# Neighbourhood attention: value products with the values stationary, two heads on the column halves of the array

### What does this kernel compute?

```python
def row_step(args):
    r, q_r = args
    r0 = jnp.clip(r - kh // 2, 0, rows - kh)
    k_band = lax.dynamic_slice_in_dim(kg, r0, kh, axis=1)
    v_band = lax.dynamic_slice_in_dim(vg, r0, kh, axis=1)
    ...
    s_win = jnp.einsum('bqhd,bywhd->bhqyw', q_r, k_band).astype(jnp.float32) + bias[None].astype(jnp.float32)
    s_win = jnp.where(col_in[:, None, :], s_win, -jnp.inf)
    s_ctx = jnp.einsum('bqhd,bchd->bhqc', q_r, kc).astype(jnp.float32)
    s = jnp.concatenate([s_win.reshape(B, H, GRID_W, kh * GRID_W), s_ctx], axis=-1)
    pr = jax.nn.softmax(s, axis=-1).astype(v.dtype)
    p_win = pr[..., :kh * GRID_W].reshape(B, H, GRID_W, kh, GRID_W)
    p_ctx = pr[..., kh * GRID_W:]
    return (jnp.einsum('bhqyw,bywhd->bqhd', p_win, v_band)
            + jnp.einsum('bhqc,bchd->bqhd', p_ctx, vc))
```

### Which lines change?

The value products take the values as the stationary side (64 columns of one head) and the turned probabilities as the moving side (128 queries). The two heads of a pair go to the two column halves of the array, so their outputs are 64 partitions each of one [128, 128] PSUM tile, which holds head columns by queries. It is produced once for two steps instead of once a step. VectorE copies it to a new tile `ot`, TensorE turns it back, and VectorE multiplies it with the reciprocal sums of both heads at once. The scores of the next query tile move ahead of the value products in TensorE's order, the output's place in PSUM moves from columns 0 to 64 to columns 384 to 512 of its bank, and the store of a pair's output goes behind the next pair's first step.

```diff
+        self.ot = t("ot", [P, P])
...
             if pair:
-                SP.wait_ge(*self.valued(16 * pair - 1))
+                SP.wait_ge(*self.valued(8 * pair - 1))
...
-        def values(n):
-            pair, h, t, t0, nt, _ = self.step(n)
-            z = n % 2
-            if n % 16 == 0:
+        def values(m):
+            pair, _, t, t0, nt, _ = self.step(2 * m)
+            if m % 8 == 0:
                 PE.wait_ge(*self.value(2 * pair + 1))
-            PE.wait_ge(*self.copied_s(n))
-            PE.wait_ge(*self.copied_v(n))
+            PE.wait_ge(*self.copied_s(2 * m + 1))
+            PE.wait_ge(*self.copied_v(2 * m + 1))
             keys = [NCTX + t0 + j for j in range(4)] + [0, 1] + ([NCTX + t0 + 4] if nt == 5 else [])
             for j, kt in enumerate(keys):
-                last = PE.matmul(self.out(), self.wt[:, z, j * P:(j + 1) * P], self.v[:, kt, 64 * h:64 * h + 64], start=j == 0, stop=j == len(keys) - 1)
+                for h in range(2):
+                    last = PE.matmul(self.out()[64 * h:64 * h + 64], self.v[:, kt, 64 * h:64 * h + 64], self.wt[:, h, j * P:(j + 1) * P],
+                                     start=j == 0, stop=j == len(keys) - 1, tile_position=(0, 64 * h))
             last.then_inc(*self.valued.inc())
+
+        def outputs(m):
+            PE.wait_ge(*self.o_moved(m))
+            PE.transpose(self.out(), self.ot[:], self.ident[:]).then_inc(*self.o_turned.inc())
         yield -1.5
         scores(0)
         for n in range(self.STEPS):
             yield n
             PE.wait_ge(*self.exped(n))
             if n:
                 PE.wait_ge(*self.copied_s(n - 1))
-                PE.wait_ge(*self.o_copied(n - 1))
+                PE.wait_ge(*self.copied_v(n - 1))
+            if n % 2 == 0 and n:
+                outputs(n // 2 - 1)
+            if n % 2 and n > 1:
+                PE.wait_ge(*self.o_copied(n // 2 - 1))
             for j in range(2 + self.step(n)[4]):
                 last = PE.transpose(ps[:, bank + 4 + j // 4, j % 4 * P:j % 4 * P + P], self.sc[:, n % 2, j * P:(j + 1) * P], self.ident[:])
             last.then_inc(*self.turned.inc())
-            yield n + 0.5
-            values(n)
             if n % 2 == 0 and n + 2 < self.STEPS:
-                yield n + 0.8
+                yield n + 0.6
                 scores(n + 2)
+            if n % 2:
+                yield n + 0.5
+                values(n // 2)
+        yield self.STEPS
+        outputs(self.STEPS // 2 - 1)

     def out(self):

-        return self.ps[:, self.bank + 5, 0:64]
+        return self.ps[:, self.bank + 5, 384:512]
...
+        def moved(m):
+            V.wait_ge(*self.valued(m))
+            V.tensor_copy(self.ot[:], self.out()).then_inc(*self.o_moved.inc())
+
+        def output(m):
+            pair, _, t, *_ = self.step(2 * m)
+            V.wait_ge(*self.o_turned(m))
+            V.wait_ge(*self.inverted(2 * m + 1))
+            if m % 8 == 0 and pair:
                 V.wait_ge(*self.stored(pair - 1))
-            V.tensor_scalar(self.o[:, t, 64 * h:64 * h + 64], self.out(), self.rs[:, z:z + 1], None, ALU.mult).then_inc(*self.o_copied.inc())
+            two = lambda x: x.rearrange("p (h d) -> p h d", h=2)
+            V.tensor_tensor(two(self.o[:, t]), two(self.out()), bc(self.rs[:].unsqueeze(2), [P, 2, 64]), ALU.mult).then_inc(*self.o_copied.inc())
...
             V.tensor_copy(self.wt[:, z, 512:nk], ps[:, bank + 5, 0:nk - 512]).then_inc(*self.copied_v.inc())
+            if n % 2 == 0 and n:
+                output(n // 2 - 1)
             if n >= 2:
-                V.wait_ge(*self.o_copied(n - 2))
+                V.wait_ge(*self.o_copied(n // 2 - 1))
             V.reciprocal(self.rs[:, z:z + 1], self.sm[:, z:z + 1]).then_inc(*self.inverted.inc())
             if n + 1 < self.STEPS:
                 yield n + 0.2
                 biases(n + 1)
-            yield n + 0.65
-            output(n)
+            if n % 2:
+                yield n + 0.65
+                moved(n // 2)
+        yield self.STEPS + 0.1
+        output(self.STEPS // 2 - 1)
...
-            if n % 16 == 15:
-                yield n + 0.8
-                pair = n // 16
-                S.wait_ge(*self.o_copied(n))
+            if n % 16 == 0 and n or n == self.STEPS - 1:
+                yield n + 0.6
+                pair = (n - 1) // 16
+                S.wait_ge(*self.o_copied(8 * pair + 7))
```

More of the change, by code:

```diff
@@ L1689, in __init__ @@
         self.edged, self.tail = sig("pool", "edged", 4), sig("dve", "tail", n // 2)
-        self.scored, self.turned, self.valued = (sig("pe", x, n) for x in ("scored", "turned", "valued"))
+        self.scored, self.turned = sig("pe", "scored", n), sig("pe", "turned", n)
+        self.valued, self.o_turned = sig("pe", "valued", n // 2), sig("pe", "o_turned", n // 2)
         self.context, self.exped, self.copied_s = (sig("act", x, n) for x in ("context", "exped", "copied_s"))
-        self.biased, self.peaked, self.copied_v, self.inverted, self.o_copied = (sig("dve", x, n) for x in ("biased", "peaked", "copied_v", "inverted", "o_copied"))
+        self.biased, self.peaked, self.copied_v, self.inverted = (sig("dve", x, n) for x in ("biased", "peaked", "copied_v", "inverted"))
+        self.o_moved, self.o_copied = sig("dve", "o_moved", n // 2), sig("dve", "o_copied", n // 2)
     def step(self, n):
@@ L1826, in dve @@
             if n >= 2:
-                V.wait_ge(*self.valued(n - 2))
+                V.wait_ge(*self.valued(n // 2 - 1))
             V.tensor_copy(self.wt[:, z, 512:nk], ps[:, bank + 5, 0:nk - 512]).then_inc(*self.copied_v.inc())
+            if n % 2 == 0 and n:
+                output(n // 2 - 1)
             if n >= 2:
-                V.wait_ge(*self.o_copied(n - 2))
+                V.wait_ge(*self.o_copied(n // 2 - 1))
             V.reciprocal(self.rs[:, z:z + 1], self.sm[:, z:z + 1]).then_inc(*self.inverted.inc())
@@ L1859, in act @@
             if n >= 2:
-                S.wait_ge(*self.valued(n - 2))
+                S.wait_ge(*self.valued(n // 2 - 1))
             S.activation(self.wt[:, n % 2, 0:512], ps[:, bank + 4], ACT.Copy).then_inc(*self.copied_s.inc())
```

### What did one profiled run look like?

The page is one execution under the profiler, slowest core; times in us unless marked ns, Lnnn a source line. Parts: engine busy times, 40 slices in busy tenths (PEclk is TensorE's granted clock), DMA queues, the critical chain, the costliest instruction groups (busy, mean ns, idle before and its releaser), DMA issues. The chain is left out here.

```text
span 3847.0 us, 82665 instructions
## 1 busy us (share of the span) xinstructions
PE 3210.8 (83%) x36108; PEld 2653.3 (69%) x36108; DVE 2134.5 (55%) x3567; ACT 1318.8 (34%) x2374; POOL 576.4 (15%) x466
## 2 busy tenths in 40 slices
PE   7999986766999999645478998779999788886699
PEld 7988874543598888534435997778888577776244
DVE  3445538876525555579675366456665354553452
ACT  3133325643412333356243223234444122221441
POOL 0200004431002000155110021011110122121100
PEclk9999997768999999755689999899999699998799
DMA  3522213224335221231252344553331421111430
GB/s 129 169 96 78 83 43 95 76 76 159 122 108 176 78 80 47 56 71 48 107 173 103 138 164 143 177 163 100 110 107 39 114 48 38 46 39 59 153 107 33
DMA packets 270500, 379.79 MB, mean 99 GB/s; under 512 B 46389, under 2 KB 209517, under 8 KB 268792
## 3 DMA queue, kind: packets, MB, share of 16 engines
q1 hardware_dynamic: 168074, 261.54, 22.0%
q10 hardware_dynamic: 102066, 112.97, 8.5%
HBM read 257.46 MB, written 118.94 MB: 98 GB/s over the span
## 5 line engine op out<-in xcount | busy, mean ns | idle before, releaser
L385 PE MATMUL psum<-proj_w_low,h_high 128*128 128x344 f32 (+1 forms) x1984 | 667.4, 336 | 18.2 <-DVE proj_y L411 14.8
L385 PE MATMUL psum<-proj_w_high,h_high 128*128 128x344 f32 (+1 forms) x1984 | 656.7, 331 | 0.0
L385 PE MATMUL psum<-proj_w_high,h_low 128*128 128x344 f32 (+1 forms) x1984 | 655.8, 331 | 0.0
L385 PEld LDWEIGHTS psum<-proj_w_low,h_high 128*128 128x128 f32 x1984 | 375.8, 189 | 34.1 <-DVE proj_y L411 16.9
L385 PEld LDWEIGHTS psum<-proj_w_high,h_high 128*128 128x128 f32 x1984 | 375.6, 189 | 6.7
L385 PEld LDWEIGHTS psum<-proj_w_high,h_low 128*128 128x128 f32 x1984 | 375.3, 189 | 6.9
L385 PE MATMUL psum<-proj_rest_w_low,h_high 128*128 128x304 f32 x640 | 207.7, 325 | 33.7 <-DVE proj_rest_w_low L400 22.1
L1424 PE MATMUL psum<-w_out,merge_yt 128*128 128x512 f32 x512 | 227.4, 604 | 1.7 <-DVE merge_yt L1307 1.7
L868 POOL TENSOR_TENSOR scan_d<-scan_b 128x384 f32<-128x384 f32 x112 | 125.4, 1120 | 616.8 <-DVE scan_b L709 606.7
L411 DVE COPY proj_y<-psum 128x344 f32<-128x344 f32 (+1 forms) x130 | 70.3, 541 | 245.4 <-PE psum L385 236.6
L1168 DVE COPY diff_wt<-psum 128x512 f32<-128x512 f32 x64 | 44.3, 692 | 282.2 <-PE psum L1114 282.2
(11 more groups left out here) (408 smaller groups left out, 6799.3 us busy)
## 6 DMA issues: line engine op xcount, KB each, us to landing
proj_raw<-in_w_in SPq DMA_DIRECT2D x24, 1376.0 KB, 6.8
proj<-proj_y ACTq DMA_DIRECT2D x192, 172.0 KB, 1.9
delta_x<-dn_qkv SPq DMA_DIRECT2D x40, 384.0 KB, 5.2
proj<-proj_y ACTq DMA_DIRECT2D x68, 224.0 KB, 1.9
dn_prep_x<-proj SPq DMA_DIRECT2D x54, 256.0 KB
proj_raw<-in_w_in SPq DMA_DIRECT2D x7, 1792.0 KB, 9.2
modulate_w<-in_mod_w SPq DMA_DIRECT2D x16, 768.0 KB, 4.7
merge_z<-proj SPq DMA_DIRECT2D x8, 1536.0 KB, 7.2
```

The source lines that it names most:

```text
L385: last = PE.matmul(self.ps[:, j % self.banks, 0:self.width], hp[:, kt, tokens], wp[:, c % 2, kt, :], start=kt == 0 and n == 0, stop=kt == ...
```

### What were the times without the change?

| | before |
|---|---|
| median of three runs | 3839.18 us (3835.11 to 3842.46) |
| the profiled execution's own time | 3848.91 us |
| its span | 3847.0 us |
| mean granted TensorE clock | 0.9 |
| TensorE matmul, busy | 3210.8 us (83%) |
| TensorE weight load, busy | 2653.3 us (69%) |
| VectorE, busy | 2134.5 us (55%) |
| ScalarE, busy | 1318.8 us (34%) |
| GpSimd, busy | 576.4 us (15%) |
| first and last value product | 2570.2 and 2985.5 us |

### What did the forecast say?

TensorE was taken to bound the changed stage: 45 us saved on value products, less 8 us of turns and switches, 37 us net, about 33 us after new waits. Predicted 3806 us, range 3786 to 3833 us.

### Faster or slower?

Run time stayed within half a per cent, down by 0.43%.

| | before | changed |
|---|---|---|
| median | 3839.09 us (12 runs) | 3825.86 us (12 runs) |
| ratio, 95% interval | | 0.9957 [0.9940, 0.9974] |
| span of the profiled execution | 3847.0 us | 3830.8 us |
| its mean granted clock | 0.9 | 0.895 |
| TensorE matmul, busy | 3210.8 us | 3185.6 us |

The kernel became faster, by 13.2 us on the medians and 16.5 us by the ratio (10 to 23 us). The forecast gain was 33 us.

The account below looks back on a forecast made before the run.

Parts of the forecast that it names:

- TensorE is the short engine, and its saved work shortens the stage until a wait takes its place: In the changed stage, 2566 to 2990 us, TensorE was taken as short: busy 102.67 us of the 110 us shown.
- 832 records at 0.062 us each, 45 us saved, 8 us of turns and mode switches added, 37 us net: Value products on TensorE: 97 us become 52 us; 32 turns add 5 us, mode switching 3 us.
- Value products' waits for their copies halved, scores wait in exchange, the two cancel: TensorE's waits before value products, part of 13.9 us idle, would halve; scores' waits for bias additions would cancel that.
- The loop of 5.4 us fits into a step of 6.6 us less 0.6 us, so about 4 us go to new waits: Turn of probabilities, copy, bias, maximum, exponential, next turn: fits, but VectorE's other work sometimes intervenes; 37 us net becomes about 33.
- From the stretch to the whole kernel: The changed stage's net saving, about 33 us after new waits, was taken as the whole kernel's gain.
- The way to the other side: Value products' column halves read the same partitions in turn, 0.107 us or more a record: 3852 us; slower had chance 0.05.

### Why the forecast had the direction and the range right, and the gain too large

The kernel became faster, and its 3825.86 us lie in the forecast range of 3786 to 3833 us. The forecast gain of 33 us was too large: measured were 13.2 us on the medians, 16.5 us by the ratio of 0.9957 (10 to 23 us), and 21.9 us (14 to 29 us) when it was timed again.

**Main cause of the outcome.** The faster time comes from value products that run alternately on the two column halves of the array, together with an order in which TensorE waits less. The gain is smaller than TensorE's saving for two reasons: TensorE then waits for the loop through VectorE and ScalarE, and not all of what the stage gained showed in the whole kernel. Between the first turn of probabilities and the delta stage TensorE's busy time fell by 36.1 us (396.72 to 360.61), and this stretch only by 25.6 us (422.2 to 396.6, again 397.1 in a second trace). In two parts: with the new order and the old products the stretch took 413.7 us, 8.5 us less, because TensorE's waits fell from 22.6 to 12.4 us. The column halves then took 37.0 us of busy time away but only 17.1 us of the stretch, because the waits rose by 18.3 us to 30.7 us.

**TensorE is the short engine, and its saved work shortens the stage until a wait takes its place.** Right, and the waits came sooner than was thought.

**832 records at 0.062 us each, 45 us saved, 8 us of turns and mode switches added, 37 us net.** The net was near the 36.1 us by which busy time fell, in part by luck. Within it the saving of the products was put too high. Those of before were taken as 97 us, with a gap at the entry into the next matmul that the 52 us of after had not; 1.48 us for 14 records are 0.106 us each, 88 us. At the measured 0.060 us the new ones take 50 us, so 38 us and not 45 us are saved. The estimated 0.1 us of mode switching was about right: the first value record comes 0.24 us after the projection record ahead of it instead of 0.14 us, and the way back takes 0.25 instead of 0.23 us. The turns back fit as well, with 0.11 and 0.14 us to the next record in two of them. With these 38 us the sum is about 31 us, an estimate; the other 5 us of the 36.1 us are not accounted for, but groups of before vary from 0.104 to 0.113 us a record. That 0.062 us, read from delta-stage products on array quarters, came so near to 0.060 us is partly luck: those records ran at a granted clock of 0.50 and the value products at 1.00.

That the alternation is what makes the records fast was shown by issuing one head's products ahead of the other's: 0.101 us a record, the stretch 22.6 us longer, and no gain left over the kernel before (0.9998).

The Trainium skill, "TensorEngine Tiling (Array Packing)", section "Performance Considerations", gives this form, a swap of the stationary and the streaming side with 2x column tiling where the streaming side has 64 columns or fewer. The trace agrees: 0.106 us became 0.060 us. The same section warns that tiling speeds up TensorE but not the emptying of PSUM. The traces agree in part: of the 18.3 us of new waits 11.6 us end with an instruction that reads PSUM (the copies and the bias addition), and 6.7 us with the exponential, which does not.

**Value products' waits for their copies halved, scores wait in exchange, the two cancel.** Wrong. With the new order alone those waits fell from 10.3 to 7.9 us, and the scores waited 0.4 us. The order still gave 8.5 us, because the turns no longer waited for the division (5.1 us before) and the value products no longer waited for the load of the values (3.6 us before). The scores' wait of 5.8 us appeared only with the faster products.

**The loop of 5.4 us fits into a step of 6.6 us less 0.6 us, so about 4 us go to new waits.** This is the step that failed in the stage. TensorE's idle time there grew by 10.5 us (25.5 to 36.0), not by 4 us; the order took 10.2 us of waits away, and the faster products brought 18.3 us of new ones. The forecast compared averages. The mean length of a step is 6.2 us after (396.6 / 64), so on average there was still room for the loop. But VectorE works in a fixed order, with pieces of other stages in between: 0.7 us each for most of those of the delta stage's preparation, 2.7 us each for six pieces of the projection. In one case it came to the turned probabilities 1.5 us late, and TensorE sat 1.64 us before the scores. That the loop takes up what TensorE saves was shown by giving TensorE still less: with value products for only 2 of the 6 or 7 key tiles TensorE was busy 24.5 us less, the stretch only 9.0 us shorter, the waits up by 15.5 us. An additional maximum of 0.55 us a step, 34.8 us of VectorE, lengthened the stretch by 16.2 us in the changed kernel and by 7.5 us in the kernel before. So work in the loop reaches the time, but it did so before the change too: the waits for VectorE and ScalarE rose by 13.7 and by 12.3 us, and that the change used up slack of the loop is not shown by this pair.

**From the stretch to the whole kernel.** The forecast took one for the other, and this step failed too. The stretch gained 25.6 us, 7 us less than the 33 us of the forecast. The whole kernel gained 16.5 us (10 to 23 us) in the first timing, another 9 us less, and 21.9 us (14 to 29 us) in the second, another 4 us less. In the two traces the missing 9.4 us are 7.6 us ahead of the stretch, 5.5 us of them already in place at about 850 us, and 3.0 us in the delta stage behind it, less 1.2 us won later. These stages are the same in all kernels. In eight traces the stretch began between 2568.0 and 2575.8 us, and the delta stage took 538.0 to 568.3 us, with a granted clock of 0.92 to 0.87, so it scatters by more than the whole gain. This scatter is enough for the missing part of one trace. Whether a part of it comes with the change every time stays open.

**The way to the other side**, in which both halves read the same partitions one after the other and the kernel takes 3852 us, didn't come: alternating halves take 0.060 us a record.

How much of the new waits is due to the pieces of other stages on VectorE, and how much to the length of the loop itself, was not separated.

### What carries over to other kernels?

Where the moving side has 64 columns, swap the sides and alternate the two column halves record by record; issued half after half, the same work gave nothing here. Before counting TensorE's saving as time, look for the loop that feeds it: with mean lengths of 5.4 us of loop in 6.6 us of step the slack looked sufficient, and yet half of the halves' saving of 37 us came back as waits. Compare changed stages by their stretch in the trace, which repeated within 0.5 us here, at the same granted clock, and don't take what the stretch gains for the whole kernel's gain.

### What did the runs show of the hardware?

- Records with 64 stationary and 128 moving columns take 0.060 us when neighbours stand on different column halves and 0.101 us when they stand on the same one, both at a granted clock of 1.00. The Trainium skill, "TensorE: Matmul & The Clock Gate", section "Part 3: Packing small matmuls — row/col tiling", says that a weight load overlaps with running matmuls only where the row group differs. Here both halves use all rows, and alternating them still removes 0.041 us of each record; the trace doesn't show whether the load or the product is what overlaps.
- Going from full-array records to column halves costs about 0.1 us (0.24 us between the starts instead of 0.14 us), once for a group of 24 or 28 records. Going back costs 0.02 us (0.25 us instead of 0.23 us).
- The delta stage's 15564 matmul records are the same in all traces, yet the stage took from 538.0 us (clock 0.92) to 568.3 us (clock 0.87).
